# Another cut of the gate products into blocks, and another order at the entry of the recurrence stage, in one step of a streaming encoder

**Profiler page.** How to read it: one execution, slowest core, us unless ns; L and a number is a source line. 1 busy time by engine, 2 the same in 40 slices (tenths; PEclk the granted TensorE clock), 3 DMA queues, 4 the chain that set the end, 5 groups by cost and what they waited for, 6 DMA issues and landing times. The chain is left out here.

```text
span 1718.5 us, 46496 instructions
## 1 busy us (share of the span) xinstructions
PE 1660.9 (97%) x20178; PEld 1369.6 (80%) x20178; DVE 873.3 (51%) x1192; ACT 773.8 (45%) x1583; POOL 509.9 (30%) x366
## 2 busy tenths in 40 slices
PE   6999999999998999999979999999999998899999
PEld 5788888888887888999858888888888887677787
DVE  5344444544445502113266777777777776544432
ACT  6565665566656412222344444444544453324420
POOL 3332212212210023221244445544554453310000
PEclk9999999999999999999999999999999999999999
DMA  6322111112123533433532222222223224376652
GB/s 235 102 84 89 46 58 67 56 57 71 59 87 144 184 118 93 146 109 111 170 107 72 72 60 73 78 84 60 73 72 90 60 81 140 108 276 228 215 180 79
DMA packets 136299, 184.41 MB, mean 107 GB/s; under 512 B 59153, under 2 KB 88337, under 8 KB 135842
## 3 DMA queue, kind: packets, MB, share of 16 engines
q1 hardware_dynamic: 129186, 170.83, 30.6%
q10 hardware_dynamic: 6912, 10.62, 1.7%
HBM read 122.42 MB, written 59.55 MB: 106 GB/s over the span
## 5 line engine op out<-in xcount | busy, mean ns | idle before, releaser
L677 PE MATMUL a_ps_proj<-a_w_hi,a_x_hi 128*128 128x512 f32 x384 | 156.5, 408 | 0.0
L677 PE MATMUL a_ps_proj<-a_w_hi,a_x_lo 128*128 128x512 f32 x384 | 150.9, 393 | 0.0
L677 PE MATMUL a_ps_proj<-a_w_lo,a_x_hi 128*128 128x512 f32 x384 | 150.1, 391 | 0.0
L587 DVE SCALAR_TENSOR_TENSOR a_stage<-a_ps_s,a_new_bias 128x256 f32<-128x256 f32 x64 | 27.2, 425 | 237.8 <-PE a_ps_s L704 237.8
L2394 PE MATMUL r_ps_gate<-gate_w_hi,gate_x_hi 128*128 128x512 f32 x272 | 116.1, 427 | 7.9 <-PEq L66 3.4
L1181 DVE SCALAR_TENSOR_TENSOR j_out<-j_ps,j_rest,j_part 128x512 f32<-128x512 f32 (+2 forms) x45 | 29.0, 644 | 173.2 <-ACT j_last_cols L1125 128.7
L2394 PE MATMUL r_ps_gate<-gate_w_lo,gate_x_hi 128*128 128x512 f32 x272 | 114.0, 419 | 0.0
L2394 PE MATMUL r_ps_gate<-gate_w_hi,gate_x_lo 128*128 128x512 f32 x272 | 114.0, 419 | 0.0
L362 POOL TENSOR_TENSOR a_xT<-a_xT,a_row 128x1024 f32<-128x1024 f32 x17 | 40.3, 2373 | 228.2 <-DMA a_row<-scratch_rstd 219.9
L470 ACT ACTIVATE a_stage<-a_stage,a_small 128x640 f32<-128x640 f32 (+4 forms) x128 | 95.8, 752 | 0.9 <-DVE a_small L595 0.9
L1055 POOL TENSOR_TENSOR j_v_prev<-j_v_prev,shift_x 128x512 f32<-128x512 f32 x17 | 21.9, 1291 | 226.8 <-DMA j_v_prev<-scratch_v_raw 215.3
(11 more groups left out here) (399 smaller groups left out, 4695.3 us busy)
## 6 DMA issues: line engine op xcount, KB each, us to landing
a_xT<-in_x_T SPq DMA_DIRECT2D x17, 512.0 KB, 3.2
scratch_xT<-a_xT SPq DMA_DIRECT2D x17, 512.0 KB, 2.6
raw<-scratch_xT SPq DMA_DIRECT2D x17, 512.0 KB, 3.9
scratch_gates<-r_gate_out SPq DMA_DIRECT2D x34, 256.0 KB, 2.3
z_gate<-scratch_gates SPq DMA_DIRECT2D x17, 512.0 KB, 4.0
a_x<-in_x_prompt SPq DMA_DIRECT2D x16, 512.0 KB, 3.9
o_x<-in_x_prompt SPq DMA_DIRECT2D x14, 512.0 KB, 4.8
out_y_prompt<-o_y SPq DMA_DIRECT2D x14, 512.0 KB, 2.9
```

The costliest lines, as they stand in the source:

```text
L587: nc.vector.scalar_tensor_tensor(out=out[:, :, OLD:WIN], in0=ps_new, scalar=SCALE, in1=new_bias[:, 2 * c:2 * c + 2, :], op0=ALU.mult, op1= ...
L677: mm = nc.tensor.matmul(ps_proj[:], a[n % 2][:, k, :], w[:, k, g * AW:(g + 1) * AW], start=(k == 0 and i == 0), stop=(k == KT - 1 and i == 2))
```

**Old kernel.**

- median of 3 runs: 1720.32 us (1718.18 to 1724.24)
- profiled execution, its own time: 1720.32 us
- its span: 1718.5 us
- TensorE busy: 1660.9 us (97%)
- VectorE, ScalarE, GpSimd busy: 873.3, 773.8, 509.9 us
- gate products (L2394), 3 x 272: 116.1 + 114.0 + 114.0 us
- granted TensorE clock, mean: 0.99

**Computes.**

```python
proj = rms_norm(h_p, norm_gain[l]) @ w_in[l]
att, rcols, g_r = split_projection(proj)
q, k, v, g_a = attn_qkv(att, q_norm_gain[l], k_norm_gain[l])
o_a = chunk_band_attention(q, k, v, rel_pos_bias[l])
prev = jnp.concatenate([jnp.zeros_like(rcols[:, :1]), rcols[:, :-1]], axis=1)
o_r, S_p = rwkv_branch(rcols, prev, zeros, g_r, *rw)
h_p = h_p + merge_out(o_a, g_a, o_r, w_out[l], h_p.dtype)
...
def wkv_scan(...):
    def step(S, inp):
        sa = jnp.einsum('bhij,bhj->bhi', S, -kk_t)
        S = (S * w_t[:, :, None, :] + sa[..., None] * (kk_t * a_t)[:, :, None, :]
             + v_t[..., None] * k_t[:, :, None, :])
        y = jnp.einsum('bhij,bhj->bhi', S, r_t)
```

**Modification.** The gate products of a tile are cut into six blocks of four in each half, at other keys. The second `solve` and the key sums get later keys. At the entry, the splits of the last two gate weights move from the first opening merge into the second, the copy of tile 0's first gates follows the first of them, and the blocks of tile 0's gates get other keys. At the end of the shift projection, three small stores move to the end of SyncE's program, one of them from ScalarE's.

```diff
--- before.py
+++ after.py
@@ -1020,9 +1020,6 @@
                         load_gate_w(4)
                         sp.wait_ge(shared.gate_x_lo, 2)
                         sp.dma_start(w_raw[1][:].rearrange("p k n -> p (k n)"), io["w_gate"][5]).then_inc(shared.gate_w_loaded[1], 16)
-                        sp.wait_ge(v_raw_stored, 16 * (DEC + 1))
-                        sp.dma_start(io["shift_v_new"][0:1, :], io["v_raw"][TILES * P:TILES * P + 1, :]).then_inc(last_stored, 16)
-                        sp.dma_start(io["shift_v_new"][1:1 + NS, :], io["v_raw_sample"][:, SL, :]).then_inc(last_stored, 16)
                         sp.wait_ge(v_stored, 64 * (DEC + 1))
                         sp.dma_start(r_consts[:], io["shape_consts"]).then_inc(shared.consts_loaded, 16)
                 if g == 0:
@@ -1038,6 +1035,12 @@
                         for j in range(2):
                             sp.wait_ge(stored[j], 16 * shift_stores(j, first_unit[1]))
                         load_xs(0)
+            for j in range(2):
+                sp.wait_ge(parted[j], mixes(len(SHIFT_UNITS) + j))
+            sp.dma_start(io["shift_new"], last_cols[:]).then_inc(last_stored, 16)
+            sp.wait_ge(v_raw_stored, 16 * (DEC + 1))
+            sp.dma_start(io["shift_v_new"][0:1, :], io["v_raw"][TILES * P:TILES * P + 1, :]).then_inc(last_stored, 16)
+            sp.dma_start(io["shift_v_new"][1:1 + NS, :], io["v_raw_sample"][:, SL, :]).then_inc(last_stored, 16)
 
         @block.gpsimd
         def _(pool):
@@ -1138,9 +1141,6 @@
                         split_gate_w(GATE_AT.index(m))
                     if g == GROUPS and m == 2:
                         split_gate_x()
-            for j in range(2):
-                act.wait_ge(parted[j], mixes(len(SHIFT_UNITS) + j))
-            act.dma_start(io["shift_new"], last_cols[:]).then_inc(last_stored, 16)
             store(len(SHIFT_UNITS) - 1)
 
         @block.vector
@@ -1441,10 +1441,9 @@
             for n in names:
                 wait(eng, ready[n], t)
 
-        FIRST_GATES = ([(0, 10), (1, 17), (2, 18), (3, 19), (4, 33), (5, 34)],
-                       [(6, 10), (7, 10.5), (8, 12), (9, 19), (10, 27), (11, 28.5)])
-        GATE_BLOCKS = (((1.1, 5), (3.2, 5), (5.2, 5), (7.3, 5), (9.3, 4)), ((13.4, 4), (17.5, 4), (19.6, 4), (23.6, 4), (28.9, 8)))
-        GATE_W_AT = ((13, 14), (14, 15), (23, 23.5), (23.1, 33))
+        FIRST_GATES = ([(0, 10), (1, 17), (2, 18), (3, 19), (4, 29)],
+                       [(5, 10), (6, 10.5), (7, 12), (8, 13), (9, 24.5), (10, 27), (11, 28.5)])
+        GATE_W_AT = ((13, 14), (10.2, 14.5))
         OUT_AT = (6.4, 8.4, 10.4, 12, 13, 14, 15, 16, 17, 18, 19, 20, 22, 24, 25, 25.5, 28.5, 30, 33, 34, 36, 37, 38, 39)
         NEXT_TURN_AT = (17, 19)
         OUT_X = tuple(slice(j * 512, (j + 1) * 512) for j in range(2))
@@ -1879,14 +1878,15 @@
                     split_x(t + 1)
 
             def first_gates(t, u, mode):
-                for i in range(4, 8 if t == 0 else 4):
-                    yield GATE_W_AT[i - 4][0]
+                for i in range(4 + 2 * t, 6 + 2 * t):
+                    yield GATE_W_AT[t][i % 2]
                     j, ks = gate_blocks[i]
                     act.wait_ge(gate_w_loaded[i % 2], 16 * (i // 2 + 1))
                     nc.scalar.activation(w_hi[:, j, ks, :], gate_block(x_raw[i % 2][:]), ACT.Copy).then_inc(w_hi_ready, 1)
+                    if i == 6:
+                        yield 11
+                        copy_gates(0, 0)
                 if t == 1:
-                    yield 4.95
-                    copy_gates(0, 0)
                     yield 28.9
                     copy_gates(0, 1)
                     split_x(1)
@@ -2102,14 +2102,14 @@
                     nc.vector.tensor_tensor(y_tok[:], y_tok[:], w_temp[:], ALU.add).then_inc(ready["out"], 1)
 
             def first_gates(t, u, mode):
-                for i in range(4, 8 if t == 0 else 4):
-                    yield GATE_W_AT[i - 4][1]
+                for i in range(4 + 2 * t, 6 + 2 * t):
+                    yield GATE_W_AT[t][i % 2] + 1
                     j, ks = gate_blocks[i]
                     dve.wait_ge(w_hi_ready, i + 1)
                     nc.vector.tensor_tensor(w_lo[:, j, ks, :], gate_block(x_raw[i % 2][:]), w_hi[:, j, ks, :].bitcast(F32),
                                             ALU.subtract).then_inc(w_lo_ready, 1)
                 if t == 1:
-                    yield 31.6
+                    yield 29.9
                     dve.wait_ge(x_hi_ready, 4)
                     nc.vector.tensor_tensor(x_lo[:], x_raw[1][:], x_hi[:].bitcast(F32), ALU.subtract).then_inc(x_lo_ready, 2)
 
@@ -2200,7 +2200,7 @@
                     last_i = nc.tensor.matmul(ps_i[:, pair_cols(c)], lora_w[HD:P, pair_cols(c)], xs[u][HD:P, CT - 1, :], start=True, stop=True)
                 last_d.then_inc(done_d, 1)
                 last_i.then_inc(done_i, 1)
-                yield 29
+                yield 30.05
                 pe.wait_ge(head_sums_ready, 1)
                 need(pe, t, "kk_hi", "kk_lo")
                 ps, done = free_bank(t, "kk_sum")
@@ -2358,7 +2358,7 @@
                     if mode == "s" and n == 1:
                         yield 28.9
                         to_streams(0)
-                    yield at + 2.4 if n == 0 else GRAM_AT[1] + 0.6
+                    yield at + 2.4
                     pe.wait_ge(rhs_ready, 2 * t + n + 1)
                     pe.wait_ge(z_ready, LP * t + L)
                     if n == 1 and mode == "p":
@@ -2379,9 +2379,9 @@
                     yield 36.5
                     to_streams(1)
 
-            def gate_products(t, j, first, n):
-
-                for i in range(first, first + n):
+            def gate_products(t, j, b):
+
+                for i in range(4 * b, 4 * b + 4):
                     k, m = divmod(i, 3)
                     if i == 0:
                         pe.wait_ge(x_lo_ready, 2 * t + 1)
@@ -2392,22 +2392,20 @@
                         pe.wait_ge(w_lo_ready, 4 * j + k // 2 + 1)
                     x, w = ((x_hi, w_hi), (x_hi, w_lo), (x_lo, w_hi))[m]
                     mm = nc.tensor.matmul(ps_gate[:], x[:, k, :], w[:, j, k, :], start=i == 0, stop=i == 3 * KT - 1)
-                if first + n == 3 * KT:
+                if b == 5:
                     mm.then_inc(gate_written, 1)
 
             def gates(t, u, mode):
 
-                for j, blocks in enumerate(GATE_BLOCKS):
-                    first = 0
-                    for key, n in blocks:
+                for j, keys in enumerate(((1.1, 3.2, 5.2, 7.3, 9.3, 11.4), (13.4, 17.5, 19.6, 23.6, 28.9, 30))):
+                    for b, key in enumerate(keys):
                         yield key
-                        gate_products(t, j, first, n)
-                        first += n
+                        gate_products(t, j, b)
 
             def first_gates(t, u, mode):
                 for b, key in FIRST_GATES[t]:
                     yield key
-                    gate_products(0, b // 6, 4 * (b % 6), 4)
+                    gate_products(0, b // 6, b % 6)
 
             def out(t, u, mode):
                 def turn(n, i):
```

**Predicted.** TensorE was taken as the limit of the recurrence (198.82 of 200 us busy), so its added time goes to the end. 1720.3 + 9.9 (blocks) - 1 (entry and stores) = 1729.2 us; predicted 1729 us, range 1723.5 to 1733.5.

**After the run.** Run time went up by 1.0%.

The changed kernel took 1735.7 us (median of 6 runs, 1733.47 to 1741.31), the kernel before 1719.51 us beside it (1717.94 to 1724.24): the ratio on record is 1.010 (95% interval 1.0084 to 1.0115), that of the two medians 1.0094: some 16 us slower. The profiled execution has a span of 1734.5 us, 16.0 us more than before.

What follows compares the result with a forecast made beforehand.

Steps and rivals of the forecast that it cites:

- The direction: Whole kernel: slower, with chance 0.78; within 0.3% 0.18, faster 0.04.
- the largest term: Recurrence tile loop: gate blocks go from ten to twelve, two more in each of 16 tiles, adding 9.9 us.
- two more blocks a tile at 0.31 us: Tile loop on TensorE: six blocks of four in each half, each added block worth 0.31 us.
- the price of a block: TensorE, tile loop: 0.21 us beyond a block's products plus 0.10 us for the small products ahead, 0.31 us.
- the slots of four already do without a wait, so I add nothing: Tile loop: shorter blocks give VectorE 0.23 us less to make the next factor; claimed cost nothing.
- 1 us to be gained by the forecast: Start of the recurrence: block 4 runs inside the key sums' 3.13 us wait, about 1 us gained; sum with stores -1 us.
- the stores do not matter: Stage change waits for SyncE's three stores, constants go ahead of two; counted with the entry at -1 us, -3 to +2.

**Why the prediction was wrong.**

The measured time is 16 us above the kernel before; 9 us were forecast, and the range ended below the result. The direction and the largest term were right; two steps were not. By the traces, up to the last tile, the tile loop, tile 0's chain with it, cost some 12 us where 9.9 us were forecast, and the entry lost 4.6 us where it and the stores together were to gain 1 us. So the loop is the larger part of the slowdown, and the entry the larger part of the miss.

**The main cause, the tile loop, was named but sized too small.** Putting only the order of the tile loop back (ten blocks of gate products for twelve, with the second solve and the key sums where they were) brought the time from 1735.7 to 1725.4 us, and a tile (from its key sums, which TensorE makes once a tile, to those of the next) from 35.48 to 34.65 us. The forecast was two more blocks a tile at 0.31 us. With only the second half of the gates, the second solve and the key sums put back, one block fewer, a tile took 35.13 us: 0.355 us for that block. With all twelve blocks kept and five products in the first of them, a tile took 35.27 us, 0.62 us more than with ten: 0.31 us a block. So the price of a block, read from the kernel before as the time of a block beyond its products and the longer group ahead of it, was of the right size.

The price stands where 128*128 products follow products on 64*64 parts of the array and the other way round. Trainium skill, TensorEngine Tiling (Array Packing), Key Properties: a change of the tiling mode drains TensorE. The trace agrees, though it shows the price and not its mechanism: within a block the products start 0.23 us apart, the first two 0.34 us apart; the key sums, which are 128*128 too, start 0.23 us after the gate product ahead of them (1001.48, then 1001.71 us).

**The step that failed in the loop: "the slots of four already do without a wait, so I add nothing".** A slot is the gate products between two links of the chain; the forecast put the loss from shorter slots at nothing, and took what some of them show for all. The slot between the first two links is longer than the others, in the kernel before 1.48 us where five products take 1.36 us in the others: VectorE's factor was not ready sooner, and the five products just about filled it. With four it still lasts 1.49 us, with a wait of some 0.28 us at its end, 15 times, and the fifth product's 0.23 us was paid for elsewhere. With one product moved back from the sixth block into the first, and the number of blocks kept, these waits vanished and a tile took 35.27 us, 0.207 us less. The 0.825 us are then 0.618 us for two more blocks, as forecast, and 0.207 us for the first slot, which the forecast left out. Of the 0.618 us, 0.355 us belong to the block in the second half; the 0.26 us left for the one in the first half were not measured alone.

**The step that failed at the entry: 1 us to be gained by the forecast, 4.6 us lost in the traces.** The forecast credited 1 us for products put into the 3.13 us wait ahead of the first key sums. The wait did shrink, to 1.12 us, but its end, which VectorE sets, did not move (865.69 us for 865.55 us): filling a wait is worth something only if a later wait ends sooner for it. The next one ended at 871.10 us for 871.22 us and simply grew to 3.81 us; the profile names no releaser for it, but ScalarE's copy of the gates ends 0.1 us ahead in both kernels (871.00 and 871.12 us).

Behind it lay what the forecast did not look at, two pieces of work put ahead of small operations on which the chain of tile 0 depends. The old order had a block of gate products behind the decay and rate products, where TensorE waits for ScalarE's rate; in the new order it came only behind that wait, which grew from 1.32 to 2.46 us. And VectorE's low part of the next input, which waits 1.58 us for ScalarE and takes 1.38 us, was put ahead of the operation that opens the chain; from the second key sums to the opening it took 5.22 us, before 3.24 us. With a block of gate products in that place again and VectorE's piece behind the opening, in the kernel that already had the tile loop back, the time went from 1725.4 to 1719.61 us, 0.1% below the kernel before (ratio 0.9989, 0.998 to 0.9998). So of the 16 us some 10 belong to the tile loop (13 by the ratios to the kernel before) and 6 to these two pieces; what each of the two costs by itself was not timed.

**The lower clock multiplies what the order exposes.** The entry's 4.62 us are made of three pieces in the traces. 1.38 us are the run of work behind the 3.81 us wait: the same twelve gate products and the small products among them took 6.93 us there and 5.55 us before (granted clock 0.55 for 0.73). 1.26 us are the stretch from the end of the wait for ScalarE's rate to the second key sums, 8.87 us for 7.61 us (0.81 for 1.00); it holds one block of gate products more, but with the two pieces put back it held that block too and took 7.60 us, at 1.00. And 1.98 us are VectorE's piece, from there to the opening. Two more differences, of 0.26 us each, cancel. The gate products start 0.43 us apart at the lower level (1.2 GHz) and 0.23 us at the higher (2.4 GHz). In the kernel before they were back at 0.23 us at 874.3 us, 3 us after the wait; in the changed kernel they fell to 0.43 us at 871.6 us and were back only near 878.5 us. Behind the 2.46 us wait they fell once more, up to 885.5 us; behind the 1.32 us wait of the kernel before they had not. Trainium skill, TensorE: Matmul & The Clock Gate, "What's actually happening": the clock depends on how busy TensorE has recently been. The trace agrees in part: the falls named here came behind waits of 2.46 to 3.81 us, but behind the 3.13 us wait ahead of the first key sums the kernel before kept its 0.23 us. The order decides how much of this there is: with the two pieces put back the first wait was 3.80 us and the clock fell behind it for as long, but it did not fall again behind the next, 1.32 us long, and the entry was as short as before within 0.5 us. Put back without the block of gate products, VectorE's piece showed no gain: the chain opened 1.9 us sooner after the second key sums, and the one run took 1737.13 us, with a granted clock of 0.71 in the 10 us that followed, for 0.85.

**Right: the stores do not matter.** The three small stores moved alone to the end of SyncE's program left the time where it was (1721.0 us, ratio 0.9993, 0.9984 to 1.0002), though the first gate product came 1.6 us later. Between the full change and the kernel before the same is seen: the first gate product 1.4 us later, but VectorE begins, when the constants have arrived, at 859.42 us for 859.25 us.

**What to carry to other kernels.**

When filler is cut into more blocks on a full TensorE, count the changes between its shapes, not the products: here each added block cost some 0.31 us, and the products themselves did not change. Then check every slot for what ends it: a slot that lasts longer than its filler is set by the other engine's answer, and filler taken out of it saves nothing there and costs its time elsewhere. At the start of a stage, follow the chain of dependences to its first link, and ask of each piece that was moved whether it now stands ahead of that link; idle time filled on the way was worth nothing here, as the next wait ended at the same moment.

**What the runs showed of the hardware that was not expected.**

The time at the lower clock level was very uneven for nearly the same work: after waits of 3.14 and 3.81 us the same twelve gate products were back at full pace 3 us after the wait in one kernel and 7 us after it in the other. Executions of one order on TensorE differ by it too: from the first key sums to the second it took 25.08 us in the changed kernel, and 26.32 us where only a VectorE operation that comes later had been moved (one execution each), so a difference of a microsecond between two entries is not yet one of order.
